# A hybrid decoder trunk on eight cores: another order for the passage from the convolution module to the first FFN

## Chip, cores and metric

The kernel runs on all 8 cores of one Trainium2 chip. Each core has a matrix engine (TensorE, PE in the rows), a vector engine (VectorE, DVE), a scalar engine (ScalarE, ACT), GpSimd (POOL) and a queue for transfers (SyncE, SP). The metric is the device time in microseconds of the slowest core; less is better.

## What is computed

Two residual layers on x of shape (2, 8192, 1024), then an RMSNorm. Each sub-layer is RMSNorm, shift and scale from a conditioning vector c, the sub-layer, a gate, and the residual add.

```python
def conformer_conv(h, ...):          # token mixer of layer 0
    u = h @ w1 + b1                  # 1024 -> 2048
    a, g = jnp.split(u, 2, axis=-1)
    u = a * jax.nn.sigmoid(g)
    u = causal_depthwise_conv(u, w_dw, width=31) + b_dw
    u = jax.nn.silu(layer_norm(u, ln_g, ln_b))
    return u @ w2 + b2
def swiglu_ffn(h, w_gate, w_up, w_down):   # D_FF = 2816, both layers
    return (jax.nn.silu(h @ w_gate) * (h @ w_up)) @ w_down
for i in range(2):
    mod = silu(c) @ ada_w[i] + ada_b[i]    # sh_m, sc_m, g_m, sh_f, sc_f, g_f
    h = modulate(rms_norm(x, norm_mix_g[i]), sh_m, sc_m)
    y = conformer_conv(h, ...) if i == 0 else multiscale_pool(h, pool_w, pool_ls)
    x = x + (1.0 + g_m) * y
    h = modulate(rms_norm(x, norm_ffn_g[i]), sh_f, sc_f)
    x = x + (1.0 + g_f) * swiglu_ffn(h, ...)
return rms_norm(x, final_g)
```

## The kernel before

Each core has 2048 tokens and a halo of 48. A token's place is a phase (token mod 8) and a block (token div 8); 262 blocks are cut into five tiles j = 0 to 4 of 54, 56, 48, 56 and 48 blocks, that is 432, 448, 384, 448 and 384 columns (tile 0 has 400 after the convolution). The 1024 channels are 8 chunks of 128.

`order()` writes one list of steps, and every engine walks through the same list and does what is its own in each step, so the list fixes the order on each engine and semaphores do the rest. `first_order()` makes its first part. There a unit `("pw1", oc, j)` multiplies the 8 input chunks with the two halves of the pointwise weights of output chunk oc (16 matmuls), and `("glu", oc, j)` has ScalarE's sigmoid and VectorE's product, which goes to UV. A chunk whose five tiles are there is convolved: SP loads it into another layout (`up_load`, 8 transfers of 16 channels, so that 8 phases by 16 channels fill 128 partitions), TensorE multiplies by band matrices that VectorE builds (`("cm", c, q)`), eight groups `("conv", c, g, h)` of 5 matmuls, ScalarE evicts each group into the same buffer, and SP stores it back to UV (`v_store`, 8 transfers). Three buffers UP are used in turn, so load c waits for store c-3. SP's order is load 0, load 1, store 0, load 2, store 1, ..., load 7, store 6, then load (6, part 1), store 7, load (7, part 1) and the stores of these parts.

Chunks 6 and 7 are convolved in two parts (h = 0 and 1), split at `SPLIT`, the first block of tile 3: the order of the last ten units is 6,0 6,1 6,2 7,0 7,1 7,2 6,3 6,4 7,3 7,4, so the first part needs three tiles. `("halo", c)` copies the last four blocks of the first part for the second.

Then comes the passage. For each tile: squares `("sq", "a3", j, c)`, statistics `("st", "a3", j)` (8 matmuls for the mean, 8 for the mean square), the root `("rt", "a3", j)` (ScalarE copies the mean, VectorE forms the variance, ScalarE takes Ln and Exp, with table loads made early by operations on a dummy), the normalization `("ln", j, c)` (VectorE subtracts and multiplies, ScalarE applies Silu; GpSimd subtracts for tiles 2 to 4), the second pointwise product `("pw2", j, do)` (64 matmuls a tile, VectorE updates x), and the norm ahead of the FFN: `("sq"/"st"/"rt"/"sc", "f0", j)`. In `order()` a loop over k runs to NTL + 3: at step k it has `ln` of tile k, `pw2` of tile k-1, the `f0` norm of tile k-2, and from k = 3 on the FFN pieces 0 and 1 of tile k-3 (`ffn_unit`: gate, up and down matmuls). `weave` merges such tracks by fractions of the base track, which stand in `PLACE`. FFN weights come by GpSimd's queue, one piece a step `("wt", L, p)`, into three slots; the wait list is in `weights` (L680). GpSimd's queue also carries the weights `w1`, `w2` and the conditioning blocks `ada`.

Four of the eight PSUM banks are used in turn by convolution, statistics, pw2 and down outputs (`bank_of`), and four in pairs by pw1, gate and up (`pair_banks`). Normalizations go through two scratch buffers TB in turn. Lines in the rows: L614 and L623 are SP's loads and stores, L868 and L871 pw1, L885 conv, L847 and L852 the mean and the square part of the statistics, L899 pw2, L913, L924 and L939 gate, up and down; ScalarE: L1037 square, L1061 to L1069 root, L1092 the shift of `f0`, L1098 Silu of `ln`, L1151 eviction of conv; VectorE: L1282 and L1284 `ln`, L1322 band matrices, L1349 update; GpSimd: L702 the first transfer of FFN weights, L720 a square.

## Time and profile before

| | |
|---|---|
| median of 3 runs | 1340.04 us (1338.79 to 1340.74) |
| the profiled execution | 1339.87 us, span of its slowest core 1338.0 us |
| spans of the eight cores | 1329.7 to 1338.0 us |
| TensorE busy | 1260.0 us, 94% |
| VectorE, ScalarE, GpSimd busy | 701.1, 539.8, 103.4 us |
| mean granted TensorE clock | 0.98 |

Times inside the run are counted from the start of the span of the profiled core. "Idle before" in a row is the time that the engine stood still before an instruction, followed by what released it. The granted clock is given as a share of full speed.

### The profile page before, as it was taken

Reading aid. Unit: us, or ns where it says so; the run is one execution under the profiler, and the core shown is the slowest. Engines: PE = TensorE matmul, PEld = TensorE weight load, DVE = VectorE, ACT = ScalarE, POOL = GpSimd, SP = SyncE. Lnnn points to the kernel's source line nnn. Section 1 sums busy time; section 2 is a strip of 40 time slices with the busy share of each in tenths; the row PEclk is TensorE's granted clock in tenths of the full one; section 3 lists DMA queues with packets and bytes.
Section 4 is the critical chain, followed back from the end, with each engine's and each line's share of the span. In section 5 each row is a group of like instructions: output and inputs, shape, how many; then the busy total and the mean of one; then the engine's idle time right before and its main releaser. Section 6 shows DMA issues by size and latency. Waiting matters only on the chain.

```text
span 1338.0 us, 23902 instructions; the slowest of 8 cores (1329.7 to 1338.0 us)
## 1 busy us (share of the span) xinstructions
PE 1260.0 (94%) x8312; PEld 718.5 (54%) x8312; DVE 701.1 (52%) x1179; ACT 539.8 (40%) x987; POOL 103.4 (8%) x143
## 2 busy tenths in 40 slices
PE   3999897789999999999999989999999999999997
PEld 1446565345555555555555655565555555555553
DVE  1456553646655544444344577676444444444766
ACT  2663487886624311111112678875111111113344
POOL 2000000022100000101001212300000000000000
PEclk8989998899999999999999999999999999999999
DMA  9958865860003109559340004325220403100222
GB/s 203 245 98 144 165 112 89 152 123 1 1 1 59 38 0 149 86 93 141 73 73 1 1 1 84 57 51 95 48 48 1 71 1 46 26 1 3 46 103 103
DMA packets 51314, 94.87 MB, mean 71 GB/s; under 512 B 20480, under 2 KB 42112, under 8 KB 43520
## 3 DMA queue, kind: packets, MB, share of 16 engines
q0 software_dynamic: 17968, 74.52, 32.1%
q1 hardware_dynamic: 33232, 18.83, 5.8%
q8 instruction: 72, 1.18, 0.4%
q14 instruction: 42, 0.34, 0.1%
HBM read 144.12 MB, written 8.39 MB: 114 GB/s over the span
## 4 chain that ended last, share of the span: by engine, by line
PE 77%; ACT 6%; DVE 5%; issue 4%; DMA 4%; SPq 4%; POOL 1%; DVEq 0%; ACTq 0%; POOLq 0%
PE ps L924 21%; PE ps L913 21%; PE ps L939 21%; PE ps L852 3%; PE ps L899 2%; PE ps L868 2%; PE ps L871 2%; SPq L614 2%; DMA sb<-w 2%; SPq L623 2%; ACT sb L1037 1%; PE ps L954 1%; DMA sb<-sb 1%; PE ps L820 1%; ACT sb L1092 1%
## 5 line engine op out<-in xcount | busy, mean ns | idle before, releaser
L1349 DVE SCALAR_TENSOR_TENSOR sb<-ps,sb 128x384 f32<-128x384 f32 (+2 forms) x560 | 350.3, 642 | 57.8 <-PE ps L939 23.1
L939 PE MATMUL ps<-sb 128*128 128x384 bf16 (+2 forms) x1760 | 345.7, 337 | 3.5 <-DVE sb L1343 3.4
L924 PE MATMUL ps<-sb 128*128 128x384 bf16 (+2 forms) x1760 | 344.5, 337 | 0.0
L913 PE MATMUL ps<-sb 128*128 128x384 bf16 (+2 forms) x1760 | 343.2, 336 | 0.8 <-DVE sb L1343 0.8
L1143 ACT ACTIVATE sb<-ps 128x384 f32<-128x384 f32 (+2 forms) x220 | 111.8, 509 | 571.2 <-PE ps L913 571.0
L1343 DVE TENSOR_TENSOR sb<-ps,sb 128x384 bf16<-128x384 f32 (+2 forms) x220 | 128.7, 585 | 404.1 <-PE ps L924 377.8
L939 PEld LDWEIGHTS ps<-sb 128*128 128x128 bf16 x1760 | 169.7, 97 | 135.6 <-issue 6.1
L924 PEld LDWEIGHTS ps<-sb 128*128 128x128 bf16 x1760 | 168.7, 96 | 137.3 <-issue 2.4
L913 PEld LDWEIGHTS ps<-sb 128*128 128x128 bf16 x1760 | 168.8, 96 | 136.0 <-issue 1.8
L1037 ACT ACTIVATE sb<-sb 128x384 bf16<-128x384 f32 (+6 forms) x200 | 99.5, 537 | 51.9 <-DVE sb L1349 34.8
L1092 ACT ACTIVATE sb<-sb 128x384 bf16<-128x384 f32 (+2 forms) x120 | 84.2, 723 | 29.2 <-DVE sb L1257 29.0
L1257 DVE TENSOR_TENSOR sb<-sb 128x384 f32<-128x384 f32 (+2 forms) x120 | 72.5, 616 | 9.5 <-ACT sb L1092 9.0
L868 PE MATMUL ps<-sb 128*128 128x448 bf16 (+2 forms) x320 | 67.7, 350 | 7.5 <-DVE sb L1269 2.9
L899 PE MATMUL ps<-sb 128*128 128x448 bf16 (+2 forms) x320 | 63.3, 345 | 6.9 <-ACT sb L1098 5.2
L871 PE MATMUL ps<-sb 128*128 128x448 bf16 (+2 forms) x320 | 65.3, 348 | 0.0
L852 PE MATMUL ps<-sb 128*128 128x384 bf16 (+3 forms) x240 | 54.1, 365 | 3.0 <-ACT sb L1037 2.4
L885 PE MATMUL ps<-sb 128*128 128x258 bf16 (+2 forms) x400 | 40.9, 261 | 14.2 <-DMA sb<-sb 5.7
L899 PEld LDWEIGHTS ps<-sb 128*128 128x128 bf16 x320 | 31.3, 98 | 35.2 <-issue 11.7
L868 PEld LDWEIGHTS ps<-sb 128*128 128x128 bf16 x320 | 30.5, 99 | 35.0 <-issue 14.9
L1322 DVE TENSOR_TENSOR sb<-sb 128x1280 bf16<-128x1280 bf16 x32 | 46.2, 1484 | 3.0 <-DMA sb<-wv 3.0
L871 PEld LDWEIGHTS ps<-sb 128*128 128x128 bf16 x320 | 31.9, 100 | 26.6 <-issue 2.4
L885 PEld LDWEIGHTS ps<-sb 128*128 128x128 bf16 x400 | 34.2, 103 | 21.4 <-issue 16.8
(77 smaller groups left out, 691.5 us busy)
## 6 DMA issues: line engine op xcount, KB each, us to landing
sb<-adaw POOLq DMA_DIRECT2D x24, 1024.0 KB, 11.5
sb<-wg POOLq DMA_DIRECT2D x8, 1024.0 KB, 10.1
sb<-wu POOLq DMA_DIRECT2D x8, 1024.0 KB, 16.6
sb<-wd POOLq DMA_DIRECT2D x8, 1024.0 KB, 21.2
sb<-w POOLq DMA_DIRECT2D x4, 1024.0 KB, 11.0
sb<-x POOLq DMA_DIRECT2D x2, 1792.0 KB, 44.9
y<-sb SPq DMA_DIRECT2D x2, 1792.0 KB, 5.8
sb<-sb SPq DMA_DIRECT2D x48, 65.5 KB, 7.3
```

What stands on the lines that cost most here:

```text
L852: m = e.matmul(bank[:, :n], ONESD, sq_buf(k, j)[:, c, :n], start=c == 0, stop=c == NCH - 1)
L868: e.matmul(pa[:, :n], w[:, jj, kc, 0:128], HA[:, kc, a:a + n], start=kc == 0, stop=kc == NCH - 1)
L871: m = e.matmul(pg[:, :n], w[:, jj, kc, 128:256], HA[:, kc, a:a + n], start=kc == 0, stop=kc == NCH - 1)
L899: m = e.matmul(cols(bank_of(s), n), W2[:, kc, do * 128:(do + 1) * 128], uv("f0", j, kc), start=kc == 0, stop=kc == NCH - 1)
L913: m = e.matmul(cols(pair_banks(s)[0], n), ring[slot_of(L, p)][0][:, kc, fi * 128:(fi + 1) * 128], uv(k, j, kc), start=kc == 0, stop=kc == ...
L924: m = e.matmul(cols(pair_banks(s)[1], n), ring[slot_of(L, p)][1][:, kc, fi * 128:(fi + 1) * 128], uv(k, j, kc), start=kc == 0, stop=kc == ...
L939: m = e.matmul(bank_of(s)[:, :n], ring[slot_of(L, p)][2][:, fi, do * 128:(do + 1) * 128], z[:, fi, :n], start=fi == 0, stop=fi == nf - 1)
L1037: e.activation(cols(sq_buf(k, j)[:, c], n), src, AF.Square).then_inc(act_sq.sem, 1)
L1092: e.activation(dst, src, AF.Identity, bias=sh[:, c:c + 1], scale=gm[:, c:c + 1]).then_inc(act_tb.sem, 1)
L1143: e.activation(sg[:, :n], pair_banks(s)[0][:, :n], AF.Silu).then_inc(act_sg.sem, 1)
L1343: e.tensor_tensor(z[:, fi, :n], pair_banks(s)[1][:, :n], SG[SGS_I[g] % 2][:, :n], ALU.mult).then_inc(dve_z.sem, 1)
L1349: e.scalar_tensor_tensor(xv(k, j, c), cols(bank_of(s), n), gate, xv(k, j, c), ALU.mult, ALU.add).then_inc(dve_x.sem, 1)
```

## The change

1. **Split of chunks 6 and 7.** It moves from tile 3 to tile 2; the order of the last ten units becomes 6,0 6,1 7,0 7,1 6,2 6,3 6,4 7,2 7,3 7,4. The first parts have their own buffers UPA, and chunks 5, 6 and 7 are convolved after units 12/13, 14/15 and 15/16 of the loop instead of 13/14, 16/16 and 18/18.
2. **SP's order.** Load 2 before store 0; loads 6 and 7 before store 6; the stores of chunks 5 and 7 (first part) go to GpSimd's queue.
3. **Statistics first.** Squares of tiles 0 and 1 are made during units 14 to 19 into the region of HA that pw1 no longer reads; their statistics follow the last unit at once. `ramp()` is new.
4. **pw2 of tile 0** runs its first four outputs chunk by chunk behind the normalization, with the second part of conv 6 around it (four groups ahead, four in between). Second parts use the four pair banks; the last one's groups are evicted by VectorE.
5. **The loop over tiles** has one step t for each tile: FFN pieces 0 and 1 of tile t, `pw2` and the `f0` norm of tile t+1, `a3` of tile t+2. Squares of a3 2, a3 4 and f0 1 go to GpSimd.
6. **Weights.** w1's blocks and w2 come in smaller parts (w2 as quarters 0-1, 3, 2), w2's on earlier waits; piece 0 of the FFN waits for statistics of tile 1 and for the first outputs of pw2.
7. **Scratch.** The first 16 normalizations take four buffers (TB and SG); a dummy loads Silu's table after the last sigmoid.

```diff
-SPLIT = TB0[3]
+SPLIT = TB0[2]
...
+    "a3": [(0.3, 0.36, 0.75), (0.12, 0.2, 0.75), (0.12, 0.2, 0.75)],
+    "sq3": [(0.55, 0.85), (0.4, 0.8)],
+    "f0": [(0.71, 0.74, 1), (0.6, 0.64, 0.95), (0.6, 0.64, 0.95), (0.6, 0.64, 0.95)],
+    "pw2": [(0.26, 0.55), (0.03, 0.38), (0.03, 0.38), (0.03, 0.38)],
...
+POOL_SQ3 = [("a3", 2), ("a3", 4), ("f0", 1)]
+POOL_V = [(5, 0), (7, 0)]
-HELD = {1: ("w1", 3), 7: ("w2", 0), 13: ("ada", 9)}
+HELD = {1: ("w1", 3), 7: ("w2", 0), 9: ("w2", 1), 10: ("ada", 9), 17: ("w2", 2)}
...
-    base += [(oc, j) for js in (TILES[:3], TILES[3:]) for oc in (6, 7) for j in js]
+    base += [(oc, j) for js in (TILES[:2], TILES[2:]) for oc in (6, 7) for j in js]
-    for c, at in enumerate(((1, 2), (3, 4), (5, 6), (8, 9), (10, 11), (13, 14), (16, 16), (18, 18))):
+    for c, at in enumerate(((1, 2), (3, 4), (5, 6), (8, 9), (10, 11), (12, 13), (14, 15), (15, 16))):
...
+    for c in range(NCH):
+        for j in range(2):
+            after[(14, 14, 15, 16, 17, 17, 18, 19)[c]].append(("sq", "a3", j, c))
+    after[19] += [("st", "a3", 0), ("mean", 0), ("vr", 0), ("rt", "a3", 0)]
...
+def ramp():
+    ln0 = [("ln", 0, c) for c in range(NCH)]
+    con6, con7 = ([("conv", c, g, 1) for g in range(NG)] for c in (6, 7))
+    out = [("st", "a3", 1), ("mean", 1), ln0[0], ("vr", 1), ln0[1]]
+    for c in range(2, NCH):
+        out += [ln0[c], con6[c - 2]]
+    out += con6[6:]
+    pw2 = with_squares([("pw2", 0, do) for do in range(NCH)], "f0", 0)
+    out += pw2[:1] + [("wt", 0, 0)] + pw2[1:] + [("rt", "a3", 1), ("st", "f0", 0), ("rt", "f0", 0)]
+    return out + con7 + [("mods", 10), ("ada", 11)] + norm("f0", 0)[3:]
...
+    for t in range(NTL):
+        tracks, pw2 = [], []
+        if t < NTL - 1:
+            at, lo, hi = PLACE["f0"][t]
+            tracks += [(norm("f0", t + 1)[:2], at, at), (norm("f0", t + 1)[2:], lo, hi)]
+            pw2 = with_squares([("pw2", t + 1, do) for do in range(NCH)], "f0", t + 1)
+        if t == 0:
+            tracks.append(([("ln", 1, c) for c in range(NCH)], 0, 0.12))
+            tracks.append(([("wt", 0, 1)], 0.02, 0.02))
+            tracks.append((sq("a3", 2), 0, 0.15))
...
+        if t < NTL - 2:
+            at, lo, hi = PLACE["a3"][t]
+            tracks += [(lnorm(t + 2)[:2], at, at), (lnorm(t + 2)[3:], lo, hi)]
+        if t < NTL - 3:
+            tracks.append((sq("a3", t + 3),) + PLACE["sq3"][t])
...
+        u = []
+        for p in range(2):
+            u += ffn_unit((0, p, t), before)
+            before = (0, p, t)
+        base = weave(u, (pw2,) + PLACE["pw2"][t]) if pw2 else u
+        out += weave(base, *tracks)
...
-                up_load(0)
-                for c in range(1, NCH):
+                for c in range(3):
+                    up_load(c)
+                v_store(0)
+                v_store(1)
+                for c in (3, 4, 5):
                     up_load(c)
                     v_store(c - 1)
+                up_load(6)
+                up_load(7)
+                v_store(6)
                 up_load(6, 1)
-                v_store(7)
                 up_load(7, 1)
                 v_store(6, 1)
                 v_store(7, 1)
...
                     if r == 0:
                         e.wait_ge(pe_pw1.sem, pe_pw1.at["pw1", NCH - 1, NTL - 1])
+                        e.wait_ge(pe_stat.sem, pe_stat.at["st", "a3", 1])
+                        e.wait_ge(pe_out.sem, pe_out.at["pw2", 0, 0])
                     elif r == 1:
                         for c in range(NCH - 3, NCH):
-                            e.wait_ge(d_v[c % 3], up_need(c, 1 if c >= 6 else 0))
+                            e.wait_ge(*stored(c, 1 if c >= 6 else 0))
...
                     if j == 0 and do == 0:
+                        for g in range(4):
+                            conv(("conv", 6, g, 1))
+                        for o in range(4):
+                            bank_free(("pw2", j, o))
+                        for kc in range(NCH):
+                            if kc in (0, 4, 6):
+                                e.wait_ge(d_w2[{0: 0, 4: 2, 6: 1}[kc]], 16)
                             e.wait_ge(act_tb.sem, act_tb.at["ln", j, kc])
+                            for o in range(4):
+                                m = e.matmul(cols(bank_of(("pw2", j, o)), n), W2[:, kc, o * 128:(o + 1) * 128], uv("f0", j, kc),
+                                             start=kc == 0, stop=kc == NCH - 1)
+                                if kc == NCH - 1:
+                                    m.then_inc(pe_out.sem, 1)
+                            if 3 <= kc < NCH - 1:
+                                conv(("conv", 6, kc + 1, 1))
...
                     if k == "a3":
-                        e.wait_ge(d_v[c % 3], up_need(c, 1 if c >= 6 and j >= 3 else 0))
+                        e.wait_ge(*stored(c, 1 if c >= 6 and j >= 2 else 0))
...
-                    if k != "fin" or j < NTL - 1:
-                        e.activation(DUM[:, 2], EPSB, AF.Sigmoid if k == "a1" else AF.Silu)
+                    if (k != "fin" or j < NTL - 1) and (k, j) != ("a3", 1):
+                        e.activation(DUM[:, 2], EPSB, AF.Sigmoid if k == "a1" or (k, j) == ("a3", 0) else AF.Silu)
```

`stored(c, h)` gives the semaphore and count of a store, for the two on GpSimd their own.

## Rows read from the trace of the kernel before

**Rows 1.** Stretches: us, busy us of each engine (instructions), granted clock, DMA share, GB/s

```profile
100.00:213.30 113.30, 104.42 (x946) 70.78 (x944) 64.98 (x77) 65.51 (x135) 4.25 (x8) 1.00 0.79 138
213.30:300.00 86.70, 65.65 (x419) 35.44 (x418) 43.55 (x78) 69.97 (x129) 13.39 (x17) 0.86 0.70 122
300.00:440.00 140.00, 138.97 (x792) 75.94 (x791) 82.64 (x137) 70.64 (x124) 17.18 (x19) 1.00 0.13 21
```

**Rows 2.** Timeline of TensorE in the loop: start us, us, line, idle before, releaser

```profile
142.98 2.37 PE L885 MATMUL ps<-sb 128*128 128x258 bf16 x20 [3.33 <-DVE sb L1322]
...
158.91 2.37 PE L885 MATMUL ps<-sb 128*128 128x258 bf16 x20 [1.90 <-DMA sb<-sb]
...
197.78 1.50 PE L885 MATMUL ps<-sb 128*128 128x154 bf16 x20 [1.11 <-DMA sb<-sb]
199.98 1.50 PE L885 MATMUL ps<-sb 128*128 128x154 bf16 x20 [0.69 <-ACT sb L1151]
```

**Rows 3.** Timeline of SP's queue: loads (L614) and stores (L623)

```profile
120.71 7.22 SPq L623 DMA_DIRECT2D sb<-sb  x8
128.08 7.28 SPq L614 DMA_DIRECT2D sb<-sb  x8
...
143.18 7.86 SPq L614 DMA_DIRECT2D sb<-sb  x8
...
175.24 5.14 SPq L623 DMA_DIRECT2D sb<-sb  x8
```

**Rows 4.** Timeline of TensorE at the upper clock, for the spacing of matmuls

```profile
207.75 3.13 PE L885 MATMUL ps<-sb 128*128 128x154 bf16 x40
...
301.32 1.46 PE L899 MATMUL ps<-sb 128*128 128x384 bf16 x8
302.62 1.55 PE L913 MATMUL ps<-sb 128*128 128x400 bf16 x8
304.01 1.67 PE L847 MATMUL ps<-sb 128*128 128x448 bf16 x8
305.52 1.67 PE L852 MATMUL ps<-sb 128*128 128x448 bf16 x8
```

**Rows 5.** Timeline of ScalarE in the passage

```profile
227.36 1.28 ACT L1061 ACT_TABLE_LOAD   x1
...
228.79 0.63 ACT L1063 ACTIVATE sb<-sb 128x400 f32<-128x400 f32 x1
...
241.94 0.72 ACT L1098 ACTIVATE sb<-sb 128x400 bf16<-128x400 f32 x1 [0.45 <-DVE sb L1284]
...
272.88 1.32 ACT L1092 ACTIVATE sb<-sb 128x400 bf16<-128x400 f32 x2
```

**Rows 6.** Timeline of VectorE: band matrices, normalization of tiles 0 and 1, update

```profile
135.82 2.88 DVE L1322 TENSOR_TENSOR sb<-sb 128x1280 bf16<-128x1280 bf16 x2
...
238.26 0.57 DVE L1282 TENSOR_TENSOR sb<-sb 128x400 f32<-128x400 bf16 x1
...
239.43 0.57 DVE L1282 TENSOR_TENSOR sb<-sb 128x400 f32<-128x400 bf16 x1
...
253.87 0.63 DVE L1349 SCALAR_TENSOR_TENSOR sb<-ps,sb 128x400 f32<-128x400 f32 x1
254.41 0.61 DVE L1282 TENSOR_TENSOR sb<-sb 128x448 f32<-128x448 bf16 x1
```

**Rows 7.** GpSimd: a group of squares, and its wait before the weights of piece 1

```profile
L720 POOL TENSOR_TENSOR sb<-sb 128x384 bf16<-128x384 f32 x16 | 14.4, 909 | 45.4 <-DVE sb L1349 45.1
...
264.31 0.54 POOL L702 DMA_DIRECT2D sb<-wg  x1 [34.09 <-DMA sb<-sb]
```

**Rows 8.** Transfers: median us to landing, whole run (first two) and 224 to 262 us

```profile
sb<-wg POOLq DMA_DIRECT2D x8, 1024.0 KB, 10.1
...
sb<-sb SPq DMA_DIRECT2D x48, 65.5 KB, 7.3
...
sb<-sb SPq DMA_DIRECT2D x17, 26.0 KB, 24.8
```

More of the change, by code:

```diff
@@ L602, in up_load @@
                     part = c >= 6
-                    e.wait_ge(dve_u.sem, dve_u.at["pw1", c, 2 if part and h == 0 else NTL - 1])
+                    e.wait_ge(dve_u.sem, dve_u.at["pw1", c, 1 if part and h == 0 else NTL - 1])
                     e.wait_ge(dve_mask.sem, dve_mask.at["mask", c])
@@ L1192, in _ @@
                         gate(s)
-                    elif s[0] == "conv":
+                    elif s[0] == "conv" and not by_dve(s):
                         conv(s)
@@ L1390, in _ @@
                         halo(s)
+                    elif s[0] == "conv" and by_dve(s):
+                        conv(s)
                     elif s[0] == "pw2":
```

347 lines of the change are left out of this document (208 added, 139 removed), and 4 rows, old and new, of the table PLACE.

## Prediction

> **What bounds the kernel now.** I read the cores first, then the stretches of the run, then TensorE's own timeline of the one bad stretch and, beside it, the timelines of the engines and queues that it waits for. The profiled core is 1338.0 us long in an execution of 1339.87 us (the median of the three runs shown is 1340.04, so the two stand for each other within 0.2 us); all eight cores lie within 8.3 us, so none is special. TensorE is busy 94% of the span, and what it loses is concentrated. From 300 to 440 us, where the two first FFN pieces run over the five tiles, it idles 1.03 of 140 us. From 100 to 213.3 us, the pointwise and convolution units, it idles 8.88 us. From 213.3 us, the end of the last pointwise tile (step pw1 7,4), to 300 us it idles 21.05 of 86.7 us and its mean granted clock is 0.86, between the levels of 1.2 and 2.4 GHz [rows 1]. That last stretch is the passage that the diff rewrites.
>
> How much is lost there? At the upper clock one matmul takes 0.174 us for 400 columns (eight start 1.39 us apart), 0.189 for 448, 0.1625 for 384, and a convolution matmul of 154 columns 0.076 us (40 in 3.13 us, less one tail) [rows 4]. The work that the trace shows from 213.3 to 300 us is 80 convolution matmuls (6.1 us), the three mean and variance pairs of tiles 0 to 2 (2.8 + 3.0 + 2.6), the second pointwise of tiles 0, 1 and 3/8 of 2 (11.1 + 12.1 + 3.9), two RMS statistics (2.9), 63 gate and up matmuls (10.9) and two conditioning blocks (1.6): 57.0 us. So the passage loses 29.7 us: 21.05 idle and 8.65 to the lower clock. More than 29.7 us can't be won in it.
>
> The loop before it has four stalls of 3.33, 1.90, 1.11 and 0.69 us [rows 2], 7.0 together.
>
> **The loop, loads and stores.** The 3.33 us before conv chunk 2 are put down to VectorE, but its last band matrix of that chunk was done at 138.7 [rows 6], and the chunk's load was issued from 128.08 to 135.4, behind store 0, and needs 7.3 us to land [rows 3, 8]: 142.7, which is when TensorE went on. In the new SP order load 2 comes before store 0, so it starts at 120.7 or earlier, lands by 136 and the stall goes: -3.3. Store 0 follows it and load 3 waits for store 0: issued from about 140 instead of 143.2, while TensorE arrives 3.3 us earlier too. So of the 1.90 I take back 0.9. For chunks 6 and 7 the first part ends at tile 2 instead of 3, both first loads run ahead of store 6, and stores 5 and 7 (16 transfers) leave SP for GpSimd, which frees about 10 us of SP (5 to 7 us for eight, rows 3) where SP is issuing back to back. Of the last 1.80 I take back 1.1; the 0.7 that stays is ScalarE's copy of eight consecutive groups. Sum of the loop: -5.3, bounds 0 (SP's order only moves the waits) and -7.0 (all four go). What is moved past on GpSimd: w2's second quarter and ada 9 are issued before store 5, w2's third part and ada 10 after store 7, and none of them has a late wait in front of these stores; a GpSimd issue of this kind takes 0.5 us. Nothing in the trace shows a small transfer on that queue; I take SP's 3 to 7 us to landing, and there are about 3 us of slack before ScalarE needs chunk 7.
>
> **The passage.** Times from here are from T, the end of pw1 7,4. Gone: the wait for load 6,1, and the second parts of conv 6 and 7 ahead of the statistics, since tiles 0 and 1 now lie whole in the first parts; squares of tiles 0 and 1 run on ScalarE during the last six units. Kept: sixteen second groups are evicted, eight of them now by VectorE. Added: one dummy table load after the last sigmoid; four scratch buffers in place of two for the first 16 normalizations. Step by step:
> - T+0.3 to 3.3: last sigmoid 0.6, a table load 1.3 [rows 5], a dummy, and the squares of chunk 7 of both tiles. TensorE waits for the first of them; statistics of tile 0 done T+4.5.
> - Mean copy 0.5, table load and dummy 1.5, Ln and Exp 1.3 to T+7.75; of tile 1 TensorE does the statistics meanwhile (to 7.5), then four second parts of conv 6.
> - VectorE normalizes a chunk in 1.17 us (two operations, rows 6). Chunk 0, then the variance of tile 1 (waits for its mean copy behind a table load, T+9.7, and takes 1.4), then seven chunks: T+19.3, ScalarE 0.75 later [rows 5]. TensorE follows chunk by chunk with four output banks; last of these T+20.8.
> - The other four outputs are bound by VectorE's updates of 0.63 us [rows 6] and matmuls of 8 x 0.174: T+26.6; last update and square T+27.9.
> - ScalarE: root of tile 1 (2.8), then Ln and Exp of the FFN norm of tile 0 (1.1), Silu's table: T+33.4. Under it lie conv 7's second part (3.0) and a conditioning block (0.8). Eight shifts at 0.66 [rows 5]: T+38.7. The first gate group ends T+39.1.
> - VectorE then has tile 1's normalization, 8 x 1.25 [rows 6], with the first two products between: done T+47.9. TensorE, which had g, u, g, u, g to do, finishes the first output of tile 1 at 49.0, then u and another output at 51.9.
> - GpSimd squares tile 2: two chunks, then the load of piece 1's weights, which waits for that normalization (T+48), then six chunks at 0.91 [rows 7]: T+55.1. TensorE waits for it and is done with tile 2's statistics at T+56.6.
> The table loads are taken at the row's 1.28 us: the next real instruction starts 1.43 us after the load does, a dummy between them [rows 5].
> The Trainium skill (ScalarE: Activation LUTs, What ACT_TABLE_LOAD costs) counts a drain of about 1.38 us to each switch of tables beside the load. By it four switches on this chain would cost an estimated 5.5 us more and the time would be 1334.4; the trace has no such gap, so the row decides.
> By T+56.6 TensorE has done 39.2 us of work (statistics 2.8 + 3.0 + 2.6, conv 6.1, second pointwise 11.1 + 3.0, FFN statistics 1.4, conditioning 0.8, six groups of gate and up 8.3), so the bare chain loses 17.4. To it I add 4.0 for the lower clock (about half of 8.65: there are gaps still, but most matmuls in them wait for VectorE anyway; bounds 0 and 8.65) and 1.6 for the stores of conv 7's second part. These are issued at T+29 to 34 into the weights of piece 0, which are issued at T+21 (the gate part lands 10.1 us after [rows 8], the others later). The trace has the like: 17 small stores issued among five large loads took 24.8 us at the median to land [rows 8], and the next weights waited 34.1 us for them [rows 7]. Here eight meet four loads; I let them land at about T+50, 2 us after they are wanted. Bounds: none, and the full 30 us, which is T+59 to 61, 11 late, about 10 more in the sum. The passage then loses 23.0 instead of 29.7: -6.7, bounds -14.9 (17.4 less the two table loads, if Silu and Sigmoid share a table, and none of the additions: 14.8) and +4.
> The Trainium skill (DMA: Bandwidth & Descriptors, Queues, rings and completion order) says that each engine goes round between its queues packet by packet. That speaks against these stores, since a small packet then waits for a large one each time; the trace agrees with 24.8 us. By it the number of small packets decides, and half as many would take 12 to 15 us: T+44, no wait, and a sum 1.6 better.
>
> **After it.** In each of the five steps TensorE has about 51 us of work for a tile of 448 columns (128 gate and up and 64 down matmuls at 0.189, 64 of the second pointwise at 0.1625, statistics 4.1). ScalarE has some 32: 8 gates and 8 to 16 squares at about 0.5, 16 normalizations at 0.7 [rows 5], two roots of 4.5 (two table loads, a dummy each, Ln, Exp). VectorE has some 31: 24 updates at 0.65, 24 products and normalizations at 0.6 [rows 6], the variance. The second pointwise runs one tile ahead of the FFN instead of two, and its norm follows in the same step. The places of the tracks leave the FFN norm the last 40%, 20 us, for a chain of about 10 us (statistics, two table loads, Ln, Exp, eight shifts). I charge +1.0 for the last shifts, bounds 0 and +8. Everything from the third piece on is only shifted.
>
> Sum: -5.3 - 6.7 + 1.0 = -11.0. From 1339.87 that is 1328.9; I say 1329.
>
> **Rivals.**
> - *The whole passage works* (0.10): stores land in time, TensorE's clock hardly falls, all loop stalls go: -7.0 - 13 = -20, about 1320. For it: 7 + 14.9 is the bound. Against: the chain above has gaps of 3 to 7 us in which the clock fell before.
> - *The transfers move the wait* (0.10): the loop gives only 2, and conv 7's stores land 8 or more late, so that GpSimd's squares, which stand behind the weight load in its queue, and TensorE's statistics of tile 2 are late: -2 + 1 + 1 = 0, 1340. For it: the 34.1 us wait in rows 7.
> - *The steps are too tight* (0.15): slower. At tiles 1 to 4 the first gate group finds its FFN norm unfinished. From 2.8 us per tile on it eats the 11 us; at 5 us it costs 20 and the kernel takes 1349. For it: before, the second pointwise was two tiles ahead, and the steps lost only 1 us [rows 1]; GpSimd must also square and centre in one queue (16 to 24 operations of 0.9 to 1.0 us per step). Against: ScalarE and VectorE have a third of each step free.
> - *Forecast* (0.65): 1321 to 1337.
>
> **How the numbers follow.** 0.2% (2.7 us) is about what a measurement of this kernel tells from no change. Faster: 0.65 + 0.10, less 0.01 for the upper end of the forecast: 0.74. Same: 0.10, the case in which the transfers move the wait. Slower: 0.15 + 0.01 = 0.16. The range, 1319 to 1341, holds the forecast, most of the full case and the no-change case; the slower case is what is left out. The forecast's own range is 1321 to 1337.
>
> **What would show it.** Loop right: no 3.3 us stall before conv 2, and pw1 7,4 ends at about 208. Wrong: that end still at 213. Passage right: first gate matmul of the FFN at about T+33, with the second pointwise of tile 0 only, statistics of tile 2 waiting for GpSimd near T+52, granted clock near 0.9. Stores: SP's last eight land at about T+50; if at T+60, the weights of piece 1 are late, and the up group of piece 1 waits for DMA. After it right: idle of TensorE between the FFN units of tiles 1 to 4 under 2 us in all. The forecast is wrong if the squares of chunk 7 wait for GpSimd's stores, if Silu needs more table loads than counted (1.3 us each on the chain), or if the five steps idle more than 1 us each.

## Result and the profile after

The changed kernel takes 1335.9 us (median), the kernel before on the same chip 1340.1. The ratio is 0.997, 95% interval 0.996 to 0.998: about 4 us faster, where 11 were forecast. Its profiled execution has a span of 1332.6 us, on core 4. A few executions in which one die ran at a lower clock are left out of all ratios and times here, though not of the times from which the expectations count (1337, 1333.9 and 1326.8 us).

The slowest core is another one than before, so the two pages can't be subtracted. I divided each core's trace at three points: the first convolution matmul, T (end of pw1 7,4), and the first gate matmul of the third FFN piece, after which both kernels do the same. Medians over the eight cores, in us:

| | first convolution to T | T to third piece | rest | idle of TensorE in the three |
|---|---|---|---|---|
| before | 91.8 | 279.6 | 844.0 | 4.1, 21.8, 17.9 |
| after | 92.8 | 272.8 | 844.9 | 5.9, 16.0, 18.3 |
| change | +1.0 | -6.8 | +0.9 | +1.8, -5.8, +0.4 |
| forecast | -5.3 | -5.7 (with the five steps' +1.0) | 0 | |

The passage gave what was forecast, the loop did not. The split at tile 2 also moves work between the two. In the loop 20 matmuls of a first part of conv 6 or 7 take 1.11 us (106 columns) instead of 1.50 (154), 1.6 us for the four such rows, and about as much comes back in the second parts, which have 152 columns instead of 104. First a second part before, at the lower clock, then one after, at the upper:

```profile
216.16 3.21 PE L885 MATMUL ps<-sb 128*128 128x104 bf16 x40 [2.68 <-DMA sb<-sb]
```
```profile
244.14 2.81 PE L983 MATMUL ps<-sb 128*128 128x152 bf16 x40
```

So the loop has 1.8 us more idle time, 1.6 us less work, and is at the lower clock for 1.7 us at the median (on four of the eight cores; before, on none), which costs at most half of that: +1.1 in sum, +1.0 measured.

The stretches of core 4, as in [rows 1] (T is at 214.5 here):

```profile
100.00:214.50 114.50, 106.53 (x953) 71.10 (x951) 65.26 (x78) 70.30 (x146) 14.36 (x27) 0.97 0.74 137
214.50:300.00 85.50, 71.45 (x451) 37.68 (x450) 51.81 (x92) 54.36 (x92) 27.22 (x32) 0.90 0.69 124
300.00:440.00 140.00, 138.80 (x790) 75.95 (x789) 78.75 (x135) 74.10 (x125) 25.29 (x27) 1.00 0.06 12
```

The second stretch has 14.05 us idle at a granted clock of 0.90, against 21.05 at 0.86. The first still has 7.97. TensorE's timeline, which answers to [rows 2] (start, us, line, form, idle before and releaser):

```profile
155.41 2.37 PE L983 MATMUL ps<-sb 128*128 128x258 bf16 x20 [1.24 <-DVE sb L1460]
...
180.72 3.64 PE L983 MATMUL ps<-sb 128*128 128x258 bf16 x20 [2.79 <-DMA sb<-sb]
...
199.08 1.11 PE L983 MATMUL ps<-sb 128*128 128x106 bf16 x20 [1.96 <-ACT sb L1279]
...
217.22 0.33 PE L946 MATMUL ps<-sb 128*128 128x400 bf16 x1 [1.55 <-ACT sb L1144]
```

The 3.33 us before chunk 2 are gone, as forecast. Two waits are new: 2.79 us before chunk 5, for its load, and 1.96 us before chunk 7, for an eviction by ScalarE. They are on nearly every core. The waits before each chunk of the loop, both halves together, medians over eight cores (and their range):

| | chunk 2 | 3 | 5 | 6 | 7 |
|---|---|---|---|---|---|
| before | 1.4 (0.8 to 3.3) | 1.2 | 0 | 1.3 | 0.1 |
| after | 0 | 1.2 | 2.4 (0 to 3.7) | 0 | 2.0 (2.0 to 2.0) |

What stands around chunk 5 and chunk 7, in the timelines of SP (L679 loads, L688 stores), of GpSimd (L744 a part of w2, L730 a conditioning block, L819 its stores) and of ScalarE (L1144 squares, L1261 the sigmoid, L1279 evictions):

```profile
158.86 6.41 SPq L688 DMA_DIRECT2D sb<-sb  x8
165.47 5.81 SPq L679 DMA_DIRECT2D sb<-sb  x8
171.43 6.84 SPq L688 DMA_DIRECT2D sb<-sb  x8
178.46 16.75 SPq L679 DMA_DIRECT2D sb<-sb  x16
```
```profile
161.78 0.53 POOL L744 DMA_DIRECT2D sb<-w  x1 [9.51 <-PE ps L969]
167.72 0.53 POOL L730 DMA_DIRECT2D sb<-adaw  x1 [5.41 <-PE ps L969]
```
```profile
196.28 1.90 ACT L1144 ACTIVATE sb<-sb 128x400 bf16<-128x400 bf16 x4
198.06 0.63 ACT L1261 ACTIVATE sb<-ps,sb 128x448 f32<-128x448 f32 x1
198.58 2.34 ACT L1279 ACTIVATE sb<-ps,sb 128x106 bf16<-128x106 f32 x8
```

Load 5 is issued from 165.47 on, and 1024 KB of ada 9 enter the DMA engines in its middle, at 167.72. Ahead of chunk 7's evictions ScalarE has four squares and a sigmoid. The experiments take these apart.

### The profile page after: what moved, and what is told of

Same layout as the page of the kernel before. It is cut to its first block, busy times and chain, and to the rows that moved or that the text cites. A ratio compares the mean times of both kernels' runs of the same rounds, so it can differ in the third digit from the quotient of the medians.

```text
span 1332.6 us, 23921 instructions; the slowest of 8 cores (1322.7 to 1332.6 us)
## 1 busy us (share of the span) xinstructions
PE 1260.3 (95%) x8312; PEld 717.1 (54%) x8312; DVE 703.3 (53%) x1187; ACT 527.1 (40%) x954; POOL 135.9 (10%) x186
## 4 chain that ended last, share of the span: by engine, by line
PE 83%; ACT 4%; DMA 4%; DVE 4%; issue 3%; SPq 0%; POOL 0%; DVEq 0%; ACTq 0%; POOLq 0%
PE ps L1036 21%; PE ps L1025 21%; PE ps L1051 21%; PE ps L1011 4%; PE ps L966 4%; PE ps L969 3%; PE ps L951 3%; PE ps L983 2%; DMA sb<-w 2%; DMA sb<-adaw 1%; PE ps L1066 1%; PE ps L921 1%; DVE sb L1395 1%; ACT sb L1144 1%; PE ps L1083 1%
## 5 line engine op out<-in xcount | busy, mean ns | idle before, releaser
L1494 DVE SCALAR_TENSOR_TENSOR sb<-ps,sb 128x384 f32<-128x384 f32 (+2 forms) x560 | 349.8, 642 | 76.6 <-PE ps L1011 33.5
L1025 PE MATMUL ps<-sb 128*128 128x384 bf16 (+2 forms) x1760 | 345.3, 336 | 6.6 <-ACT sb L1216 4.9
L1051 PE MATMUL ps<-sb 128*128 128x384 bf16 (+2 forms) x1760 | 344.6, 337 | 2.5 <-DVE sb L1488 2.4
L1036 PE MATMUL ps<-sb 128*128 128x384 bf16 (+2 forms) x1760 | 344.6, 337 | 0.0
L1488 DVE TENSOR_TENSOR sb<-ps,sb 128x384 bf16<-128x384 f32 (+2 forms) x220 | 128.7, 585 | 390.7 <-PE ps L1036 372.7
L1025 PEld LDWEIGHTS ps<-sb 128*128 128x128 bf16 x1760 | 169.0, 96 | 144.4 <-issue 10.8
L1036 PEld LDWEIGHTS ps<-sb 128*128 128x128 bf16 x1760 | 168.6, 96 | 137.1 <-issue 2.2
L1051 PEld LDWEIGHTS ps<-sb 128*128 128x128 bf16 x1760 | 169.7, 97 | 133.8 <-issue 4.1
L1144 ACT ACTIVATE sb<-sb 128x384 bf16<-128x384 f32 (+5 forms) x176 | 88.9, 540 | 59.4 <-DVE sb L1494 46.7
L1395 DVE TENSOR_TENSOR sb<-sb 128x384 f32<-128x384 f32 (+2 forms) x120 | 72.7, 624 | 9.5 <-ACT sb L1216 9.0
L966 PE MATMUL ps<-sb 128*128 128x384 bf16 (+2 forms) x320 | 68.8, 354 | 7.7 <-DVE sb L1407 2.9
L797 POOL TENSOR_TENSOR sb<-sb 128x448 bf16<-128x448 f32 (+3 forms) x64 | 58.1, 921 | 124.1 <-DVE sb L1494 123.5
L969 PE MATMUL ps<-sb 128*128 128x384 bf16 (+2 forms) x320 | 66.5, 353 | 0.0
L1011 PE MATMUL ps<-sb 128*128 128x448 bf16 (+2 forms) x288 | 56.4, 341 | 1.5 <-ACT sb L1222 1.2
L966 PEld LDWEIGHTS ps<-sb 128*128 128x128 bf16 x320 | 30.7, 100 | 35.6 <-issue 16.0
L730 POOL DMA_DIRECT2D sb<-adaw x24 | 13.1, 549 | 334.1 <-PE ps L921 327.7
L969 PEld LDWEIGHTS ps<-sb 128*128 128x128 bf16 x320 | 32.3, 101 | 27.6 <-issue 4.0
L1435 DVE SCALAR_TENSOR_TENSOR sb<-ps,sb 128x384 bf16<-128x384 f32 (+2 forms) x30 | 19.4, 649 | 52.1 <-ACT sb L1261 52.0
```

The source lines that it names most:

```text
L966: e.matmul(pa[:, :n], w[:, kc, 0:128], HA[:, kc, a:a + n], start=kc == 0, stop=kc == NCH - 1)
L969: m = e.matmul(pg[:, :n], w[:, kc, 128:256], HA[:, kc, a:a + n], start=kc == 0, stop=kc == NCH - 1)
L1011: m = e.matmul(cols(bank_of(s), n), W2[:, kc, do * 128:(do + 1) * 128], uv("f0", j, kc), start=kc == 0, stop=kc == NCH - 1)
L1025: m = e.matmul(cols(pair_banks(s)[0], n), ring[slot_of(L, p)][0][:, kc, fi * 128:(fi + 1) * 128], uv(k, j, kc), start=kc == 0, stop=kc == ...
L1036: m = e.matmul(cols(pair_banks(s)[1], n), ring[slot_of(L, p)][1][:, kc, fi * 128:(fi + 1) * 128], uv(k, j, kc), start=kc == 0, stop=kc == ...
L1051: m = e.matmul(bank_of(s)[:, :n], ring[slot_of(L, p)][2][:, fi, do * 128:(do + 1) * 128], z[:, fi, :n], start=fi == 0, stop=fi == nf - 1)
```

## Experiments

Every ratio is to the kernel before, with its 95% interval. "Loop" is the first convolution to T and "passage" is T to the third piece, medians over eight cores, 91.8 and 279.6 before, 92.8 and 272.8 after. Each run has one profile. A loop that an edit leaves alone came out at 92.0 to 92.8, and a passage left alone at 270.8 to 272.8, so a difference of under 1 us of loop or 2 us of passage says nothing by itself. Where the intervals of two ratios overlap, as those of most single edits do, it is the waits that carry the reading and not the times.

**1. The load of the conditioning block later.**

```diff
-HELD = {..., 10: ("ada", 9), 17: ("w2", 2)}
+HELD = {..., 13: ("ada", 9), 17: ("w2", 2)}
```

> The changed kernel with the modulation load ada 9 issued after unit 13 of the loop, as before, instead of after unit 10. Theory A (ada 9 shares the queues with load 5 and makes it land in about 10 us instead of 2.6): the stall of 2.1 to 3.7 us ahead of convolution chunk 5 goes on all cores, the loop falls from 92.8 us to about 90.5, and the kernel ends 2 to 3 us (0.15 to 0.2%) earlier than the changed one, ratio to the kernel before about 0.995 to 0.996. Theory B (load 5 is late because the SP queue's order and chunk 5 being one unit ahead leave it too little time, ada 9 is incidental): stall and time stay as in the changed kernel, 0.997. Theory C (the transfer of ada 9 meets load 6 and 7 instead): the stall only moves to chunk 6 or 7, loop 92 to 93 us.

Ratio 0.9997 (0.998 to 1.001), loop 94.6. The stall before chunk 5 went on every core, and one of 5.2 to 6.3 us came before chunk 7, for its load, also on every core (core 4):

```profile
193.90 1.93 PE L983 MATMUL ps<-sb 128*128 128x106 bf16 x20 [5.56 <-DMA sb<-sb]
```

Theory C, and dearer than it said. Ada 9 does hold up the load behind it, but this is not the way to be rid of it.

**2. Squares of tiles 0 and 1 one unit later.**

```diff
-            after[(14, 14, 15, 16, 17, 17, 18, 19)[c]].append(("sq", "a3", j, c))
+            after[(15, 16, 16, 17, 17, 18, 18, 19)[c]].append(("sq", "a3", j, c))
```

> The changed kernel with the squares of the first two tiles spread over units 15 to 19 of the loop instead of 14 to 19. Theory A (the wait of 1.96 us of convolution chunk 7 is for a ScalarE eviction that stands behind four squares): the wait falls below 0.7 us on all cores, the loop falls by 1 to 1.5 us, time 1 to 1.5 us under the changed kernel, ratio to before 0.996. Theory B (the same ScalarE work merely comes later): the wait goes, and the end of the last pw1 or the first statistics come later by as much; loop plus passage unchanged at about 365.6 us, ratio 0.997.

Ratio 0.995 (0.9935 to 0.997), loop 90.8, passage 271.6. The wait before chunk 7 fell from 1.96 to 0.18 us on all cores and the passage did not grow. Theory A: the loop lost these 2 us to the order on ScalarE alone.

**3. SP's order as before.**

```diff
-                for c in range(3):
-                    up_load(c)
-                v_store(0)
-                v_store(1)
-                for c in (3, 4, 5):
+                up_load(0)
+                for c in range(1, 6):
                     up_load(c)
                     v_store(c - 1)
```

> The changed kernel with the first loads and stores of SP in the order of before (load c, then store c-1, for c = 1 to 5), all else changed. Theory A (it is load 2 ahead of store 0 that took the stall before convolution chunk 2 away): that stall returns with 0.8 to 3.3 us by core, the loop grows by 1 to 2 us over the changed kernel's 92.8 and the ratio to before is 0.998 to 1.0. Theory B (the two stores gathered ahead of load 3 push loads 3 to 5 back and that costs as much as the stall gave): the stall at chunk 5 shrinks by 1 to 2 us while that of chunk 2 returns, loop within 0.5 us of 92.8, ratio 0.997.

Ratio 0.998 (0.9965 to 0.999), loop 94.3, passage 272.1. The wait before chunk 2 is back with a median of 1.05 us (0.5 to 2.4), that before chunk 5 is as it was (2.5). Theory A: the new order is worth about 1.5 us in the loop, not the 3.3 and more that core 0 showed.

**4 and 5. The two stores back on SP, and only that of chunk 5.**

```diff
-POOL_V = [(5, 0), (7, 0)]
+POOL_V = []
...
                 up_load(6)
+                v_store(5)
                 up_load(7)
                 v_store(6)
                 up_load(6, 1)
+                v_store(7)
                 up_load(7, 1)
```

> The changed kernel with the stores of chunks 5 and 7 on SP, at the places they had before among the last loads, instead of on GpSimd. Theory A (the two stores on GpSimd keep SP free for the last loads): each load behind them is issued later by the store's wait, new stalls of 1 to 3 us ahead of chunk 7 or of the second parts, loop 94 to 96 us, ratio to before 0.998 to 1.0. Theory B (there is slack; where the stores stand is of no account): the loop stays within 0.5 us of 92.8 us and the ratio at 0.997. By the arithmetic of the prediction the two stores gave nothing of their own in the loop.

Ratio 1.004 (1.0025 to 1.005): slower than the kernel before. The loop is 92.5, so theory B holds there; but the passage is 280.4, 7.6 us longer, which neither theory had. SP reaches the store of chunk 7 only behind eight transfers of load (6, part 1), and the squares of chunk 7 wait for it, on ScalarE and through it on TensorE (core 4, ahead of the statistics of tile 0, where the changed kernel waits 1.55):

```profile
205.14 7.21 SPq L679 DMA_DIRECT2D sb<-sb  x8
212.49 5.64 SPq L688 DMA_DIRECT2D sb<-sb  x8
```
```profile
222.77 1.00 ACT L1146 ACTIVATE sb<-sb 128x400 bf16<-128x400 bf16 x2 [7.11 <-DMA sb<-sb]
```
```profile
223.45 0.49 PE L948 MATMUL ps<-sb 128*128 128x400 bf16 x1 [8.77 <-ACT sb L1146]
```

With `POOL_V = [(7, 0)]`, store 5 on SP behind load 6:

> The changed kernel with only the store of chunk 5 given back to SP, behind load 6; that of chunk 7 stays on GpSimd. Theory A (of the two stores on GpSimd only that of chunk 7 counts, as the statistics of the first tile wait for it: with both on SP they waited 7.1 to 10.7 us instead of 1.55): the wait stays at 1.55 us, the time within 1.5 us of the changed kernel's 1337, ratio 0.996 to 0.998. Theory B (the store of chunk 5, which on SP waits for its evictions ahead of load 7, makes load 7 late): a new stall of 1 to 4 us ahead of chunk 7, ratio 0.998 to 1.001.

Ratio 0.997 (0.996 to 0.998), loop 91.9, passage 270.7, the wait 1.55 us. Theory A: of the two stores on GpSimd only that of chunk 7 counts.

**6. Both large loads out of the way of loads 5 to 7** (on top of the later squares).

```diff
-HELD = {1: ("w1", 3), 7: ("w2", 0), 9: ("w2", 1), 10: ("ada", 9), 17: ("w2", 2)}
+HELD = {1: ("w1", 3), 7: ("w2", 0), 8: ("ada", 9), 16: ("w2", 1), 17: ("w2", 2)}
```

> The kernel with the later squares, and the two transfers from memory that stand among the convolution loads taken out of their way: the 1024 KB modulation load ada 9 after unit 8 instead of 10, and the 512 KB part of W2 after unit 16 instead of 9. Theory A (each load of memory costs the convolution load that follows it its own time on the shared DMA engines: 1024 KB is some 5 us at the 200 GB/s of this stretch): nothing large lies ahead of loads 5 to 7, so the stalls ahead of chunks 5 and 7 both go, the loop falls from 90.8 us with the later squares to 87 to 89, and the time is 2 to 3 us under the 1333.9 of that kernel, ratio to before 0.993. Theory B (the traffic only changes its place): a stall of 2 to 5 us appears ahead of chunk 4 or 6, or ahead of the second parts, where the W2 part now lies, and the loop stays at 90 to 92 us, ratio 0.995 to 0.997.

Ratio 0.995 (0.994 to 0.997), loop 92.5. Chunks 5 and 7 don't wait; chunk 4 waits 4.0 us (2.8 to 5.5), and the second parts 1.4 to 4.7. Theory B.

**7. One eighth of ada 9** (on top of the later squares): only the first of eight input chunks of that conditioning block is loaded.

> The kernel with the later squares, of modulation block 9 only one of eight input chunks is loaded (128 KB instead of 1024), so its values are not the reference's; all else is the same. Theory A (the loop is held by what the DMA engines must carry between 150 and 200 us; wherever the block was put, a stall of 3 to 6 us followed): without it the stall ahead of chunk 5 (2.5 to 4.1 us) falls below 1 us, none appears at 6 or 7, and the loop falls from 90.8 us to 87 to 88.5. Theory B (chunk 5 is asked for too early whatever is carried): 2 us or more of the stall stay, the loop 90 us or more.

Ratio 0.992 (0.989 to 0.994), loop 86.6, its idle 1.05 instead of 3.9. Theory A: the stall before chunk 5 is 896 KB of this block. In 160 to 182 us the changed kernel's DMA engines are busy in nearly every slice, which leaves no place to put it:

```profile
DMA  7999999999999999999939899979997999999964
...
sb<-adaw POOLq DMA_DIRECT2D x1, 1024.0 KB, 10.8
sb<-sb SPq DMA_DIRECT2D x15, 64.5 KB, 6.6
sb<-sb SPq DMA_DIRECT2D x8, 65.5 KB, 9.3
```

**8. Chunk 5 a little later** (on top of the later squares). Before, its halves followed units 13 and 14.

```diff
-    ... (10, 11), (12, 13), (14, 15), (15, 16))):
+    ... (10, 11), (13, 13), (14, 15), (15, 16))):
```

> The kernel with the later squares, with all eight groups of convolution chunk 5 after unit 13 of the loop instead of after units 12 and 13. Theory B (chunk 5 one unit ahead is what costs): a unit of pw1 of about 3.2 us fills the wait for load 5, the stall falls to 0 to 1 us, store 5 and what depends on it have room enough, loop 88 to 89 us, 1 to 2 us under the kernel with the later squares. Theory A (traffic): load 5 comes when it comes, so TensorE does gain the unit of work, but load 6 or 7 now shows the lack of bandwidth: a new stall of 1 to 3 us, loop 90 to 91 us.

Ratio 0.992 (0.990 to 0.9935), loop 87.2, passage 271.4. Chunk 5 waits under 0.2 on seven cores and 0.4 on one, and no other wait took its place (chunk 6 waits 0.9 on one core, chunk 4 0.8 and 2.2 on two; in the changed kernel chunk 4 waits 2.6 on one). Theory B. The traffic is the same; TensorE has another unit to do while it lasts. So the load is late because of ada 9, and it costs time because the order asks for the first half of chunk 5 a unit too soon. With this and the later squares the loop is 4.6 us shorter than before: 2.6 is idle time (1.5 instead of 4.1), the rest mainly the work that the new split moves out of it.

**9 and 10. Conditioning block 10 and its load at the start of the passage, and the matmuls alone.**

```diff
-    out = [("st", "a3", 1), ("mean", 1), ...
+    out = [("st", "a3", 1), ("mods", 10), ("ada", 11), ("mean", 1), ...
...
-    return out + con7 + [("mods", 10), ("ada", 11)] + norm("f0", 0)[3:]
+    return out + con7 + norm("f0", 0)[3:]
```

> The changed kernel with modulation block 10 and the load ada 11 moved from behind the second parts to the start of the passage, ahead of the first weights. Theory A (in the changed kernel ada 11 is issued at 248 us, with the stores of chunk 7 right behind it; they take a median of 16.9 us to land, and the next weights wait for them): with 1024 KB less in their way the stores land in 10 to 13 us, the second weights are issued 3 to 5 us sooner, the third tile's statistics come sooner, and the time falls by 1 to 3 us, ratio 0.995 to 0.996. Theory B (the stores wait behind the first weights, issued at 236 us, not behind ada 11): nothing changes but that the weights land later, ratio 0.997 to 0.998.

> The changed kernel with only the matmuls of modulation block 10 moved to the start of the passage; the load ada 11 stays behind the second parts. It splits the gain of the run that moved both (1328.1 us). Theory A (the matmuls of the block fill the wait for the first statistics, where TensorE is idle anyway, and no longer stand between the second parts and the first gate): most of those 8 to 9 us under the changed kernel come with the matmuls alone, 1328 to 1331 us, ratio 0.991 to 0.993. Theory B (it was the 1024 KB of ada 11 that stood ahead of the stores of chunk 7 and of the second weights): the time stays within 2 us of the changed kernel's 1337, ratio 0.996 to 0.998, and the second weights are again issued about 53 us after the last pw1 instead of 49.

The second run moves only `("mods", 10)` and leaves `("ada", 11)` where it was in the list. Its load still comes sooner, since GpSimd no longer waits for these matmuls: on core 4 it is issued at T+23.3, right behind the weights of piece 0, where the changed kernel issues it at T+33.8; with both moved it is ahead of these weights, at T+8.8.

Both: ratio 0.991 (0.990 to 0.993), passage 266.5. Matmuls alone: 0.996 (0.995 to 0.997), passage 272.8. So theory B of the second run: of 6.3 us of passage the matmuls alone give nothing, and the load must be ahead of the first weights to give it; behind them and ahead of the stores it does not help. The transfers of 224 to 270 us in the changed kernel, of 216 to 262 with both moved, and of 224 to 270 with the matmuls alone (median us to landing; the last row of each is the two stores of SP's second parts):

```profile
sb<-wd POOLq DMA_DIRECT2D x2, 1024.0 KB, 22.0
...
sb<-sb SPq DMA_DIRECT2D x16, 38.0 KB, 15.3
```
```profile
sb<-wd POOLq DMA_DIRECT2D x2, 1024.0 KB, 20.1
sb<-adaw POOLq DMA_DIRECT2D x1, 1024.0 KB, 8.3
sb<-sb SPq DMA_DIRECT2D x16, 38.0 KB, 9.1
```
```profile
sb<-adaw POOLq DMA_DIRECT2D x1, 1024.0 KB, 28.8
sb<-sb SPq DMA_DIRECT2D x16, 38.0 KB, 16.1
```

The chain behind them on GpSimd's queue, after, with the load moved, and with the matmuls alone (core 4; T at 214.5, 207.6, 213.1):

```profile
248.27 0.53 POOL L730 DMA_DIRECT2D sb<-adaw  x1 [10.56 <-PE ps L921]
248.81 1.62 POOL L797 TENSOR_TENSOR sb<-sb 128x384 bf16<-128x384 bf16 x2
267.58 0.59 POOL L771 DMA_DIRECT2D sb<-wg  x1 [17.14 <-PE ps L1011]
268.17 0.54 POOL L773 DMA_DIRECT2D sb<-wu  x1
268.69 0.55 POOL L775 DMA_DIRECT2D sb<-wd  x1
269.23 5.64 POOL L797 TENSOR_TENSOR sb<-sb 128x384 bf16<-128x384 bf16 x7
```
```profile
256.50 0.60 POOL L771 DMA_DIRECT2D sb<-wg  x1 [14.57 <-DVE sb L1422]
```
```profile
267.12 0.60 POOL L771 DMA_DIRECT2D sb<-wg  x1 [19.30 <-DMA sb<-sb]
```

After: piece 1's weights, T+53.1 (the row names a matmul of pw2 as the releaser, which is not in the wait list of this issue; on all eight cores the last store of SP lands 0.6 us or a little more ahead of it); moved: T+48.9, as soon as the normalization of tile 1 lets them; matmuls alone: T+54.0, waiting for the stores. Six of tile 2's squares, and so its statistics, stand behind that issue. TensorE idles 4.3 us between the first gate and the third piece instead of 7.4 and is at the lower clock for 6.8 us instead of 13.7 (medians), together the 6 us.

**11. Two table loads less** (on top of the later squares).

```diff
-                    if (oc, j) == (NCH - 1, NTL - 1):
-                        e.activation(DUM[:, 3], EPSB, AF.Silu)
...
-                        ... AF.Sigmoid if k == "a1" or (k, j) == ("a3", 0) else AF.Silu)
+                        ... AF.Sigmoid if k == "a1" else AF.Silu)
```

> The kernel with the later squares, and without two of ScalarE's table preloads around the end of the last pw1: the Silu one after the last gate is dropped (the table of Ln is loaded next anyway), and the one after the first rsqrt is for Silu instead of Sigmoid, so that the first normalization needs no load of its own. Theory A (both stand on the chain from the last gate to the first pw2, 1.28 us of load and 0.20 of its activation each): the 1.55 us wait of the second statistics group shrinks to about 0.1, and the first pw2 comes 1.3 us earlier behind the normalization; from the end of pw1 to the first pw2 11.9 becomes 9 to 10.5 us, time 2 to 3 us under the 1333.9 of the kernel with the later squares. Theory B (TensorE's second convolution parts and their loads fill that stretch): the waits turn into waits for the loads of the second parts, 0 to 1 us gained.

Ratio 0.993 (0.992 to 0.9945), 1330.9 us where the later squares alone have 1333.4; the intervals of the two ratios overlap, and loop and passage together are 1.8 us shorter. The 1.55 us wait is gone; T to the first pw2 is 10.2 us on three cores and 10.5 to 12.5 on the others, where the second part of conv 6 waits 3.0 to 4.1 us for its load (on those three 1.5 to 2.1). Between the theories, near A.

**12. GpSimd's squares behind the weights.**

```diff
-            tracks.append((sq("a3", 2), 0, 0.15))
+            tracks.append((sq("a3", 2), 0.04, 0.15))
```

> The changed kernel with GpSimd's squares of the third tile begun after the second weights instead of ahead of them, so that no GpSimd multiplication runs while VectorE applies the shift of the first feed-forward tile. Theory A (GpSimd's multiplications hold VectorE up: the shift at 248.5 us took 2.37 us instead of 0.56): that shift takes 0.56 us, the two first gate waits of 1.95 and 1.82 us shrink to about 0.9 in sum, the time falls by 1 to 2 us, ratio 0.996. Theory B (the two gate waits are the chase of ScalarE and VectorE down the chunks, whatever GpSimd does): they stay, ratio 0.997.

Ratio 0.997 (0.996 to 0.998). The eight shifts of VectorE, after and here:

```profile
248.01 5.78 DVE L1395 TENSOR_TENSOR sb<-sb 128x400 f32<-128x400 f32 x8
```
```profile
244.71 4.04 DVE L1395 TENSOR_TENSOR sb<-sb 128x400 f32<-128x400 f32 x8
```

The second gate wait (1.82) went, but the statistics of tile 2 then wait 3.8 to 5.4 us in all for GpSimd, where they waited 1.2 to 4.1. Theory A's mechanism is real, its gain is not: both squares are needed soon.

**13 to 16. Together.** The later squares, fewer table loads and block 10 early:

> The three edits that each helped, together: the later squares (by themselves 1333.9 us), the two table loads left out (with the squares 1330.9), modulation block 10 and its load at the start of the passage (by itself 1328.1). Theory A (they act at different places and add up: 3.1, 3.1 and 9 us under the changed kernel's 1337): 1321 to 1324 us, ratio about 0.987. Theory B (block 10 and the shorter tables fill the same wait of the first statistics; the second parts' loads then bind): 1324 to 1327 us, ratio 0.989 to 0.990.

Ratio 0.9905 (0.989 to 0.992), loop 89.8, passage 266.2. 1324.8 us, nearer to theory B: on six cores TensorE now waits 1.4 to 3.5 us ahead of block 10, mostly for ada 10. With a part of w2 later as well:

> The kernel with all three helpful edits, and the 512 KB part of W2 loaded after unit 16 instead of 9, ada 9 left after unit 10. Theory A (the part of W2 is what pushes load 5 back with ada 9): the stall ahead of chunk 5 of 2 to 4 us shrinks by 1 to 2, 1 to 2 us under the kernel with the three edits. Theory B (load 5 waits behind ada 9 alone, and the W2 part now delays the loads of the second parts, as it did by 1 to 2 us when ada 9 was moved too): 0 to 3 us over it.

Ratio 0.990 (0.9885 to 0.991), 1326.1 us. Undecided as a whole: the stall of chunk 5 stays (1.3 to 3.7), the wait for ada 10 grows to 1.3 to 5.6. With chunk 5 later instead:

> The kernel with the three helpful edits (1326.8 us), and convolution chunk 5 after unit 13. If chunk 5 can wait, the loop falls by what it fell in the same edit without the other two, 1 to 2 us, and so does the time: 1325. If the stall only moves: 1326 to 1327.

Ratio 0.986 (0.984 to 0.989), loop 87.7, passage 265.4, 1320.8 us. And with `16: [("mods", 9), ...]` in place of 17:

> The same as the kernel with three helpful edits and chunk 5 later, with modulation block 9 (its matmuls, and the load ada 10 behind them) after unit 16 instead of 17. In the kernel with three edits TensorE waited 1.35 to 3.45 us for ada 10 at the start of the passage, ahead of block 10. Theory A (ada 10 is issued too late): issued 3 us sooner, it lands sooner, the wait goes, 1 to 2 us are won. Theory B (the DMA engines are full there with the loads of the second parts): those loads come later instead, nothing is won, or the second parts show the wait.

Ratio 0.986 (0.984 to 0.988), 1320.8 us: the wait for ada 10 is gone, four cores wait 1.0 to 1.5 us for the load of a second part instead, and the time is that of the run ahead of it. Theory B. These two are the fastest here, 18 us under the kernel before on their chip (1339.0). Its stretches (core 4, T at 205.3):

```profile
100.00:205.30 105.30, 102.29 (x945) 69.45 (x946) 64.23 (x76) 69.47 (x144) 13.78 (x26) 1.00 0.84 152
205.30:300.00 94.70, 84.39 (x542) 45.88 (x540) 60.84 (x109) 62.20 (x106) 27.53 (x32) 0.95 0.63 109
```

The first has 3.01 us idle, against 7.97 in the changed kernel, and the clock doesn't fall there; the second 10.3 at 0.95, against 14.05 at 0.90.

## Why the prediction was wrong

The direction was right, the size was not: 4 us of 11. The step that failed is the loop, "Sum of the loop: -5.3", with bounds of 0 and -7.0; it grew by 1.0, outside both. The prediction took the slowest core for a typical one ("none is special"): its loop idles 7.2 us, but over the cores that is 2.0 to 7.2 with a median of 4.1, so 5.3 us of stalls were not there to be won. The waits before its chunks changed by -1.4, -1.3, +2.4 and +2.0 (2, 6, 5, 7), 1.7 in sum, which is the idle time (+1.8).

- *Load 2 first, -3.3.* The mechanism is right (experiment 3), the size was read on core 0. The wait there was 3.33 us; over the cores of the kernel before it runs from 0.8, with a median of 1.4. Of the 4.1 us by which core 0 is longer than the median core, its stalls in the loop are 3.0. The order gives about 1.5.
- *Chunks 3, 6 and 7, -2.0.* Chunk 6's wait of 1.3 went; chunk 3's stayed at 1.2.
- *What the sum left out, +4.4.* Chunk 5 also moved, its halves from units 13 and 14 to 12 and 13, and ada 9 from 13 to 10. The diff shows both; I noted ada 9 only as something ahead of store 5 on GpSimd's queue, not as 1024 KB beside load 5 on the same DMA engines. Experiments 7 and 8 each take that wait of 2.4 away, by either end. And squares of unit 14 stand ahead of the evictions of chunk 7: 2.0 (experiment 2). Both costs were in the order of steps; I had costed what the edit removes from the loop and not what it puts into it.
- *The stores on GpSimd, no gain of their own.* Wrong: without that of chunk 7 the passage is 7.6 us longer and the kernel slower than before (experiment 4). I asked whether GpSimd would be late with it and not what SP would do.
- *The passage, -6.7, with the steps -5.7.* Right in size, it is 6.8 shorter, and in most of its steps. On core 4 the statistics of tile 0 end at T+4.5 (forecast 4.5), the last pw2 of tile 0 at T+27.6 (26.6), the first gate starts at T+35.2 (33.4), tile 2's statistics end at T+62.5 (62.2, that is 56.6 and the 4.0 and 1.6 added to it). The sum holds one wrong reading that cancels out, which is luck: the 80 convolution matmuls of the stretch before have 104 columns and not 154, some 4.4 us at the 1.11 of the row of 106 columns and not 6.1, so the kernel before loses more than 29.7 there; the changed kernel has the 152 columns. The 1.6 us that the same move takes out of the loop stand nowhere in the -5.3, so by its own reading the loop should have lost 6.9.
- *Stores of conv 7's second part, 1.6 of these.* Under-sized. They were to land at T+50 and did at T+52.5 (50.5 to 54.0 over the cores), and the issue of piece 1's weights waited 3.1 us for them on core 4, as the normalization of tile 1 was done at T+50.0; taking ada 11 out of their way gave 6.3 us, since the lower clock goes with the wait. The rule of rounds by packet of the Trainium skill (DMA: Bandwidth & Descriptors, Queues, rings and completion order), by which they would have landed at an estimated T+44, was too hopeful beside four large loads: these eight took 16.9 us at the median. With ada 11 ahead of the weights, three loads are left beside them; they took 10.3 and landed at T+44.2.
- *The drain of 1.38 us at a table switch* (ScalarE: Activation LUTs, What ACT_TABLE_LOAD costs, of the Trainium skill): the runs speak against it. In experiment 11 the switch behind the last sigmoid is gone, and the statistics of tile 0 end at T+2.94 instead of T+4.45 on all eight cores, 1.51 us sooner; the load and its dummy in the rows are 1.28 and 0.20.
- *The five steps, +1.0.* They end at the third piece, and from the second of them to there TensorE idles 1.2 us (1.0 before), under the 2 us that the prediction asks for; the charge was 0.8 too high. The stretch from the third piece on grew by 0.9 where nothing was forecast: 0.4 more idle time, and 16.3 us at the lower clock instead of 13.1. Why is not shown.
- *The rivals.* The second, in which the transfers move the wait, came nearest: they did so in the loop. But its loop still won 2, and its stores of conv 7 landed 8 us late.

What stays open: why the lower clock appears in the loop on four cores, why core 0 had the longest wait before chunk 2, and whether the 1.2 us before chunk 3 can go.

## What to carry to other kernels

A stall read on the slowest core can be the worst case of it, as it may be what makes the core the slowest: take its median over the cores before it enters the sum. When a change moves the border between two stages, count the work that goes with it in both. When an order of steps is rewritten, go through every step that comes earlier and ask what it now waits for, and count each large transfer against every small one beside it, whatever queue either is on. Putting a unit of work in front of the late transfer took the wait away here (experiment 8); moving the transfer only moved the wait (1 and 6).
